# Weighing two late quads in pairs and moving two subtractions from GpSimd to VectorE, at the seam between two transformer blocks

**Profiler page.** How to read it: one execution, slowest core, us unless ns; L and a number is a source line. 1 busy time by engine, 2 the same in 40 slices (tenths; PEclk the granted TensorE clock), 3 DMA queues, 4 the chain that set the end, 5 groups by cost and what they waited for, 6 DMA issues and landing times. The chain is left out here.

```text
span 2204.9 us, 23844 instructions
## 1 busy us (share of the span) xinstructions
PE 1678.0 (76%) x9190; PEld 815.3 (37%) x9190; DVE 729.9 (33%) x1659; ACT 445.9 (20%) x966; POOL 325.3 (15%) x317
## 2 busy tenths in 40 slices
PE   6998879879777878879787676666766667676665
PEld 6987855545333333349576511111100111111111
DVE  3256267776776776544352200000000000000001
ACT  4255133223113222234320200000000000000001
POOL 0042023424432433310130000000000000000000
PEclk9999989999998988989896797777677777777877
DMA  6451479999999999964002599999999999999997
GB/s 238 134 176 53 144 295 385 419 420 421 419 420 421 421 421 420 421 273 152 1 3 95 215 407 419 420 420 420 420 420 421 421 421 420 421 420 421 421 420 322
DMA packets 111668, 738.58 MB, mean 335 GB/s; under 512 B 14048, under 2 KB 15712, under 8 KB 27616
## 3 DMA queue, kind: packets, MB, share of 16 engines
q1 hardware_dynamic: 74432, 468.91, 52.6%
q0 software_dynamic: 36864, 268.45, 29.4%
q10 hardware_dynamic: 288, 0.08, 0.0%
HBM read 736.35 MB, written 1.05 MB: 334 GB/s over the span
## 5 line engine op out<-in xcount | busy, mean ns | idle before, releaser
L2401 PE MATMUL ps<-arena,xe 128*32 128x512 f32 x2048 | 384.0, 841 | 196.7 <-DMA arena<-in_experts_in 195.1
L1093 PE MATMUL ps<-arena 128*128 128x512 f32 x820 | 410.1, 652 | 112.2 <-ACT arena L1275 106.0
L2472 DVE TENSOR_TENSOR low<-low,ps 128x512 f32<-128x512 f32 x16 | 11.0, 687 | 889.6 <-PE ps L2401 889.6
L1093 PEld LDWEIGHTS ps<-arena 128*128 128x128 f32 x820 | 166.1, 208 | 336.3 <-issue 198.8
L1481 DVE CUSTOM_DVE_ANT_0 arena<-arena,ps 128x1024 f32<-128x1024 f32 x205 | 247.6, 1218 | 123.2 <-DMA arena<-in_peer,arena 123.0
L988 POOL DMA_INDIRECT arena<-in_peer,arena x205 | 195.7, 954 | 434.9 <-PE ps L1093 332.4
L2401 PEld LDWEIGHTS ps<-arena,xe 128*32 128x32 f32 x2048 | 48.7, 124 | 521.0 <-DMA arena<-in_experts_in 499.0
L2425 PE MATMUL ps<-arena,hT 128*32 128x512 f32 x1024 | 162.6, 736 | 81.1 <-DMA arena<-in_experts_down 69.5
L2501 POOL TENSOR_TENSOR low<-h,hT 128x512 f32<-128x512 f32 x2 | 2.5, 1264 | 945.0 <-DVE h L2485 945.0
L1275 ACT ACTIVATE arena<-ident,arena 128x128 f32<-128x128 f32 x256 | 83.5, 391 | 151.9 <-DVE arena L1491 147.8
L2425 PEld LDWEIGHTS ps<-arena,hT 128*32 128x32 f32 x1024 | 25.9, 122 | 201.1 <-DMA arena<-in_experts_down 164.3
(11 more groups left out here) (424 smaller groups left out, 1961.0 us busy)
## 6 DMA issues: line engine op xcount, KB each, us to landing
arena<-in_experts_in SPq DMA_DIRECT2D x256, 1024.0 KB, 26.9
arena<-in_experts_down SPq DMA_DIRECT2D x128, 1024.0 KB, 26.9
ring<-in_stream SPq DMA_DIRECT2D x44, 512.0 KB, 4.1
arena<-in_stream SPq DMA_DIRECT2D x36, 512.0 KB, 3.7
arena<-in_stream SPq DMA_DIRECT2D x14, 1024.0 KB, 7.0
arena<-in_peer,arena POOLq DMA_INDIRECT x205
h<-in_x SPq DMA_DIRECT2D x1, 1024.0 KB, 5.9
arena<-in_sel SPq DMA_DIRECT2D x1, 1024.0 KB, 5.9
```

The costliest lines, as they stand in the source:

```text
L1093: last = nc.tensor.matmul(ps[:, 4 + 2 * t + half, :], diag[:, n % DIAGS, :], slot(n)[:, D + half * BANK:D + (half + 1) * BANK], start=firs ...
L2401: last = nc.tensor.matmul(ps[32 * j:32 * (j + 1), 4 + r // KB, :], xe[:, k, :], w[:, j * BANK:(j + 1) * BANK], start=(k == 0), stop=(k == ...
```

**Starting point.**

| what | value |
|---|---|
| time, median of 3 (lowest to highest) | 2210.85 us (2209.73 to 2213.28) |
| profiled execution: its own time / its span | 2206.68 us / 2204.9 us |
| busy PE / DVE / ACT / POOL | 76% / 33% / 20% / 15% of the span |
| mean granted TensorE clock | 0.844 |
| mean DMA rate | 335 GB/s |
| dot of a pick on VectorE (L1481) | 1218 ns mean |
| diagonal on ScalarE (L1275) | 391 ns mean |

**Reference program.**

```python
def peer_ffn(h, wq, subkeys, u, v):          # 8 heads x 16 picks for every token
    ...                                      # product keys give idx and softmax weights g
    a = gelu(sum(h * u[idx]))                # one dot for every pick
    return sum(g * a * v[idx])               # weighted sum of rows of v

x = x + peer_ffn(rmsnorm(x, norm_ffn), ...)
x = rmsnorm(x, norm_final)                   # block 1 ends
xn = rmsnorm(x, norm_mix_w_2)                # block 2 begins
proj = xn @ w_in_2                           # the hybrid mixer's projection
...                                          # mixer, then an expert-choice FFN of 16 experts
```

**Change tried.** Quads 61 and 62 of 64 (the two ahead of the last) are weighed in two groups of two instead of one group of four. The low parts of weight units 0 and 1 are subtracted by VectorE instead of GpSimd: that of unit 0 between the scaling of the second tile's rows and the evacuation of its transposes, that of unit 1 behind the low parts of the activations. TensorE's wait for them uses one semaphore for all units.

```diff
@@ merge_and_peer
-        size = 2 if j < HALVED else 1 if j == QUADS - 1 else G
+        size = 2 if j < HALVED or QUADS - 3 <= j < QUADS - 1 else 1 if j == QUADS - 1 else G
@@
-    f_high, f_low0, f_low, f_done, f_kept = (sem(f"mix2_{n}") for n in ("high", "first_low", "low", "done", "kept"))
+    f_high, f_low, f_done, f_kept = (sem(f"mix2_{n}") for n in ("high", "low", "done", "kept"))
@@ gpsimd
-            for u in range(2):
-                pool.wait_ge(f_high, u + 1)
-                high, low = parts_of(u)
-                nc.gpsimd.tensor_tensor(low, raw2(u), high.bitcast(F32), ALU.subtract).then_inc(f_low0, 1)
-
@@ tensor, mix2_unit
-                if u < 2:
-                    pe.wait_ge(f_low0, u + 1)
-                else:
-                    pe.wait_ge(f_low, u - 1)
+                pe.wait_ge(f_low, u + 1)
@@ vector
             second_scale(1)
+            mix2_low(0)
             second_evacuate(1)
             second_low(1)
-            for u in range(2, F_UNITS):
+            for u in range(1, F_UNITS):
                 mix2_low(u)
```

**After the run.** The kernel needs nearly the same time, 0.28% less.

| | before | after |
|---|---|---|
| median of 7 runs (lowest to highest) | 2211.53 us (2209.73 to 2214.76) | 2204.50 us (2201.72 to 2207.71) |
| ratio, 95% interval | | 0.9972 (0.9960 to 0.9983) |
| profiled execution: time / span | 2206.68 / 2204.9 us | 2207.33 / 2205.5 us |

The change makes the kernel faster by 0.28%, 6.2 us by the ratio, between 3.8 and 8.8 us by its interval. Both intervals hold 0.9982, a gain of 4.0 us.

The account below looks back on a forecast made before the run. The prediction took a serial chain at the seam, not an engine's load, as the bound. Savings of 2.1 + 1.9 = 4.0 us, cut to about 3.5 by ScalarE, gave 2207.4 us, range 2204.5 to 2210.8.

Parts of the forecast that it names:

- Counting the seam in full: Serial stretch ahead of the expert weights' requests: every microsecond saved there was claimed to shorten the whole time in full.
- TensorE's backlog: Last picks: pairs let TensorE start earlier, so the last pick's first half is in h 2.1 us sooner.
- GpSimd and VectorE: VectorE's 128x512 product, overlapped by GpSimd's two subtractions, takes 2.62 us against 0.69 for a like-sized addition; 1.9 us expected back.
- ScalarE's bound: ScalarE's activations before the table load: load only 3.2 us earlier, so the saving of 4.0 us is cut to about 3.5.
- The subtractions on VectorE: Unit 0's, about 1.2 us, fits the 1.67 us before VectorE's evacuation; unit 1's comes while TensorE is busy with unit 0.
- The feared clock: Gaps between pairs lower TensorE's clock, doubling the last picks and lasting into the mixer: about 2216 us; slower by over 0.2%: 0.08.

**Why the prediction was right in direction and range, and which step was off.**

**The main cause.** The seam, the chain between the start of the last pick's dot and TensorE's first weight unit of block 2, became 4.02 us shorter, from 16.70 to 12.68 us: 2.11 us because TensorE no longer lags behind the last diagonal, 1.93 us because VectorE's product of 128x512 no longer waits for GpSimd (2.62 to 0.69 us). The end follows the seam, as far as the intervals can tell: a pure delay of 3.8 us put at the seam of the kernel before made it slower by a ratio of 1.0017 (1.0006 to 1.0028), and a delay of 3.75 us put into the changed kernel left no gain to be seen (0.9997, 0.9986 to 1.0008). 4.02 us of 2211 is a ratio of 0.9982. The change was timed twice, 0.9972 (0.9960 to 0.9983) and 0.9984 (0.9975 to 0.9993), and both hold it, the first only just.

**Counting the seam in full: borne out.** The prediction counted every microsecond of the seam, because the expert weights that bound the rest are asked for behind it. In all eight profiled executions, those with delays or with parts of the change among them, the stretch from the first matmul of the experts (L2401 before, L2394 after) to the end of the span took 938.1 to 939.0 us. So what is gained ahead of the experts reaches the end. The scatter lies between: from TensorE's first weight unit to the experts single executions took 287.9 to 297.0 us.

**TensorE's backlog: right, with its size.** The prediction put the last pick's start at its own diagonal and the addition of its first half 2.1 us sooner; the trace has 2.11. The gathers landed as before, for the last of them reuse slots of an earlier quad: the last was issued 21.40 us ahead of the last dot in both. Half of the pairs would have done: with quad 61 weighed whole again and only quad 62 in pairs the seam was just as short, 12.68 us.

**GpSimd and VectorE: right in size, incomplete in mechanism.** The prediction expected 1.9 us back from the product, and 1.93 came. It added this to the 2.1 as if the two were independent. They are not: with the pairs alone and GpSimd's subtractions kept, the seam gained only 0.86 us, since both products then met a subtraction and took 2.44 and 2.12 us. With the subtractions moved alone it gained 1.92 us. The sum held only because both parts were made together, and the prediction gives no reason why they should add up.

This agrees with the Trainium skill, SBUF — State Buffer, section "Who interferes with whom", by which a VectorE instruction with two SBUF inputs and a GpSimd instruction that reads SBUF contend for one read interface, held for a whole instruction. The traces agree: the addition with one input in PSUM took 0.67 to 0.69 us beside GpSimd's subtractions, and the products with both inputs in SBUF ended 0.54 and 0.55 us after the subtraction that they met.

**ScalarE's bound: the step that missed.** The prediction cut the sum from 4.0 to about 3.5 us, because ScalarE would begin its table load only 3.2 us sooner and part of that would show. Nothing of it showed. The three activations ahead of the load took 2.15 us from start to load (965.06 to 967.21) where "some 0.8 us" each, 2.4 together, had been put: they started 0.80 and 0.63 us apart and the load 0.72 behind the third, as the read of an accumulator (0.19 us) begins before its activation ends. The trace of the kernel before had the same steps, 0.62 us between two of them and 0.73 to the load at 970.33:

```profile
968.98 0.63 ACT L1360 ACTIVATE arena<-arena 128x512 f32<-128x512 f32 x1 [1.94 <-DVE arena L1597]
...
969.60 0.61 ACT L1356 ACTIVATE arena<-h 128x512 f32<-128x512 f32 x1
```

In the changed kernel the load began 6.56 us after the last dot's start, 3.66 us sooner than before (10.22), and ended at 968.49, when VectorE's mean was done at 968.45. The root, whose input had been the last to come, lost nothing. So the term was 0 and not 0.5 us.

**The number: partly luck.** The measured 2204.50 us, where 2207.4 had been predicted, lies on the lower edge of the range, 2204.5 to 2210.8, and 2.2 us of its gain of 6.2 are not explained by the seam. It fell among the cases faster by over 0.2%, which the prediction gave 0.30; the second measurement, 0.16%, fell within 0.2%, which it gave 0.62. The predicted gain of 3.5 us is the 3.5 of the second measurement, but the traces put the seam's gain at 4.02.

**The subtractions on VectorE: right.** That of unit 0 took 1.22 us and ended while TensorE still made the transposes; VectorE waited a further 0.53 us for them (1.67 before). That of unit 1 ended at 975.14, and TensorE worked on from 973.33 without a gap.

**The feared clock: it fell, and did no harm.** The strongest case against was that gaps between pairs lower TensorE's clock and double the last picks. In the changed kernel the granted clock did drop around the gap ahead of quad 62:

```profile
945.40:950.30 4.90, 3.03 (x6) 1.14 (x5) 2.68 (x5) 0.90 (x3) 0.00 (x0) 0.84 1.01 425
950.30:952.40 2.10, 2.10 (x4) 0.73 (x4) 1.38 (x3) 0.20 (x1) 0.00 (x0) 0.56 0.69 281
952.40:957.00 4.60, 4.60 (x12) 2.03 (x11) 2.75 (x6) 1.37 (x5) 0.00 (x0) 1.00 0.16 62
```

These are stretches of the changed kernel: from:to and length, busy us of TensorE, its weight loads, VectorE, ScalarE and GpSimd, then TensorE's granted clock, DMA share and GB/s. From 950.30 to 952.40 the clock is 0.56, near the lower of its two levels (1.2 of 2.4 GHz), and from 952.40 on it is full again. The picks had slack enough to catch up, for the last one waits for its diagonal. Nor does it take pairs to lower the clock: in the kernel before it fell about as far, behind the gap ahead of quad 61:

```profile
941.40:945.40 4.00, 3.93 (x5) 1.64 (x6) 1.37 (x3) 0.90 (x4) 0.00 (x0) 0.58 1.02 418
```

Over the whole execution the clock did not fall either: in the second measurement its mean was 0.847 over the 12 runs of the changed kernel and 0.845 over the 23 of the kernel before. The mixer is a case of its own, told at the end.

**What is not settled.** The first measurement, 6.2 us by its ratio, is 2.2 us above the seam's 4.0. No trace shows a cause for more, the second measurement gave 3.5 us, and 4.0 is inside both intervals; the difference may be the scatter of the runs, but that is not shown.

**What to carry to other kernels.**

In a serial stretch between two phases, read each event as a distance from the last common arrival (here the last dot), not from the start of the span: single executions of this kernel differed by more than the whole gain. Before two savings are added, ask whether the first moves an instruction under something that the second removes: here the parts gave 0.86 and 1.92 us alone and 4.02 together. When only the last item's latency counts, look first at the group just ahead of it: here halving that one was enough, and halving the group before it too gave nothing at the seam.

**What the runs showed of the hardware.**

The same stretch of the mixer of block 2 took between about 48 and 54 us in the profiled executions, longer where TensorE's mean granted clock in it was lower. The stretch from its weight products to its last output, in the kernel before, and the same one in the changed kernel, with the columns as above:

```profile
1135.90:1183.90 48.00, 35.80 (x336) 30.65 (x336) 13.35 (x31) 5.05 (x13) 0.00 (x0) 0.72 0.00 1
```

```profile
1132.70:1186.20 53.50, 41.73 (x336) 35.96 (x336) 13.34 (x31) 5.05 (x13) 0.00 (x0) 0.60 0.00 1
```

The work is the same, 336 matmuls, but the mean granted clock is 0.72 and 0.60, and the second takes 5.5 us more. With the low parts moved alone it took 48.3 us at 0.70, with only quad 62 in pairs 53.7 at 0.59. The changed kernel itself, profiled a second time, took 49.9 us at 0.68, so the same kernel does not always take the same time in it. Whether the pairs have a part in it is not settled: the three profiled executions of kernels without them took 48.0 to 48.3 us, the five of kernels with them 49.6 to 53.7. A lasting cost as large as that difference would show in the times of the change, whose intervals both hold the seam's whole 4.0 us. This spread is larger than the 4.02 us of the change, and it hid the gain in the first pair of profiles: the changed kernel was 3.1 us ahead at the last matmuls before this stretch (1131.8 against 1134.9) and 2.3 us behind at its last evacuation (1185.8 against 1183.5).
